# Half expert before full expert: the order of two expert phases in a mixture-of-experts decoder kernel

## The chip, the cores and the metric

The kernel runs on one core of a Trainium2 chip. The metric is the device time of one execution in microseconds (us).

## What is computed

The program is a two-layer decoder trunk on 256 tokens of width 1024 in float32. Each layer has a mixer (retention, sliding-window attention and a convolution behind one input and one output projection); layer 0 then has a dense SwiGLU, layer 1 a mixture of 8 experts with hidden width 3584, of which each token uses two:

```python
def moe(h, w_router, w_gate, w_up, w_down):
    t = h.reshape(B * S, D)
    logits = (t @ w_router).astype(jnp.float32)
    top_vals, top_idx = lax.top_k(logits, TOP_K)
    weights = jax.nn.softmax(top_vals, axis=-1)
    gates = jnp.sum(one_hot(top_idx, N_EXPERTS) * weights[..., None], axis=1)
    for e in range(N_EXPERTS):
        y = y + gates[:, e:e + 1] * (silu(t @ w_gate[e]) * (t @ w_up[e])) @ w_down[e]
```

All eight experts' weights are read from memory once: 8 x 42 units of 1 MB.

## The kernel before

The mixer, dense and routing stages end at about 429 us. Only the expert stage behind them is touched by the change.

**Tiling.** The experts are sorted by how many tokens they have and taken in four pairs: a *full* expert with 128 token slots, and a *half* expert with 64. An expert has seven steps of 512 hidden columns, so there are 28 steps (`STEPS`), and `n, i = s // EC, s % EC` are the pair and the step within it. A step has six units of 128 x 2048 floats (1 MB): units 0 to 3 hold gate and up columns, units 4 and 5 the rows of the down projection. Units 4 and 5 of step s-1 are worked off within step s (`step_units`, line 54): the order is 0, 4, 5, 1, 2, 3, and in the first step of a later pair 0, 1, 4, 5, 2, 3. In what follows F(s) is the full phase of step s on all engines, with its six units, and H(s) the half phase. Before, the order is F(0) H(0) F(1) H(1) and so on.

**Loads.** `PLAN` (line 74) is the order of all 336 units. SyncE (lines 430 to 453) issues it two units at a time, 2 MB in one transfer, into a ring of ten slots in `raw` and `raw_more`. Before it issues pair m it waits until the unit nine places earlier has left its slot: a full unit leaves when VectorE has split it (`lo_done`), a half unit when TensorE has multiplied it (`half_used`).

**A full unit** is split into two parts, w_hi by ScalarE (`expert_hi`, line 766) and w_lo by VectorE (`expert_lo`, line 1261), in three slots (`SPLIT`); then TensorE multiplies it in 12 matmuls (`times_full`, lines 1721 and 1727). **A half unit** goes to TensorE as it lands, in 8 matmuls (`times_half`, lines 1741 and 1746).

**Between the steps.** After F(s), ScalarE applies silu (`act_full`, line 791), VectorE multiplies by up (`hid_full`, line 1275), TensorE transposes the result at the head of F(s+1) (`turn_full`, line 1756), ScalarE rounds it (`round_full`, line 785) and VectorE makes the rest (`rest_full`, line 1269). F(s+1)'s units 4 and 5 of step s wait for that rest. The half side has the like: `act_half_gate` (line 802), `hid_of_half` (line 1279), `turn_half` (line 1762), `copy_half` (line 795).

**Once per pair.** `turn_gates` stands behind the full phase of i = 2. In steps i = 3 to 6 of the first three pairs TensorE gathers the tokens of the next pair, one quarter per step (`gather`, line 1704, 8 matmuls), and ScalarE and VectorE round it into `t_hi`, `t_half` and `t_lo` (`round_x`, `rest_x`); with i = 3 also `slot_gates` (line 1778). In the step i = 1 of later pairs the finished pair is scattered back into the residual, a `scatter` ahead of each of units 1, 2, 3 and one behind (lines 1786 and 1794), which VectorE adds to x (line 1284).

**The order on each engine is written out by hand.** ScalarE before (line 819): round_full(s-1), units 2 to 5 in order of F(s), act_full(s), the once-per-pair work with `round_x`, copy_half(s-1), *the first two units of F(s+1)*, act_half_gate(s). VectorE (line 1306) has the same order. TensorE (line 1818): turn_full, six full units, gather, turn_half, six half units. So two units of the next full phase are split while TensorE works on the half phase, ahead of act_half_gate and round_full.

Of the kernel before, what the change touches and what calls it, by code (L numbers as in the profile page):

```python
# [14 lines left out]
ACT = mybir.ActivationFunctionType  # L15
# [24 lines left out]
EC = FE // 512  # L40
# [6 lines left out]
FULL, HALF = "full", "half"  # L47
PAIRS = NE // 2
STEPS = PAIRS * EC
# [4 lines left out]
def step_units(s):  # L54

    if s == STEPS:
        return [(s - 1, 4), (s - 1, 5)]
    if s == 0:
        return [(s, b) for b in range(4)]
    if s % EC == 0:  # L60
        return [(s, 0), (s, 1), (s - 1, 4), (s - 1, 5), (s, 2), (s, 3)]
    return [(s, 0), (s - 1, 4), (s - 1, 5), (s, 1), (s, 2), (s, 3)]


def expert_units():

    units = [u for s in range(EC) for u in step_units(s)]
    return units + [(EC - 1, 4), (EC - 1, 5)]


UNITS = expert_units()


def expert_plan():

    plan = [(role, *u) for s in range(STEPS) for role in (FULL, HALF) for u in step_units(s)]
    down = {role: [(role, *u) for u in step_units(STEPS)] for role in (FULL, HALF)}
    return plan[:-2] + down[FULL] + plan[-2:] + down[HALF]

# [61 lines left out]
def trunk(nc, t_in, out):  # L141
    ctx = ExitStack()
    with ctx:
# [172 lines left out]

        FINAL_BANKS = (0, 1, 3, 7)
        X_BANKS = (2, 3, 5, 7)

        def split_hi(act, c, turn):  # L320
            act.wait_ge(raw_loaded[c % RAW], 16 * (turn + (c // RAW + 1)))
# [278 lines left out]
        def _(act):  # L600
# [165 lines left out]
            def expert_hi(s, block):  # L766

                c, m = full_unit(s, block), AT[FULL, s, block]
                act.wait_ge(*expert_loaded(m))
                act.wait_ge(multiplied, c - SPLIT + 1)  # L770
                act.activation(w_hi[:, c % SPLIT, :], raw_slot(m), ACT.Copy).then_inc(hi_done, 1)  # L771

            def round_x(n, q, b):
                act.wait_ge(x_gathered, 4 * n + q + 1)
                for i in range(2):
                    k = 2 * q + i
                    scale = gain_cols[:, 3 * KD + k:3 * KD + k + 1]
                    act.activation(t_hi[:, k, (n % 2) * P:(n % 2 + 1) * P], bank[b][:, i * 192:i * 192 + 128], ACT.Copy,
                                   scale=scale).then_inc(x_hi, 1)
                    act.activation(t_half[:, n % 2, k, :], bank[b][:, i * 192 + 128:(i + 1) * 192], ACT.Copy,  # L780
                                   scale=scale).then_inc(x_half, 1)

            def round_full(s):
                act.wait_ge(full_turned, s + 1)
                act.activation(act_hi[:, :], bank[2][:, :], ACT.Copy).then_inc(full_hi, 1)
# [16 lines left out]
                act.activation(gact_half[64:128, :], bank[7][0:64, :], ACT.Silu).then_inc(half_acted, 1)  # L802

            for q in range(4):
                round_x(0, q, FINAL_BANKS[q])
            for u in step_units(0)[:2]:
                expert_hi(*u)
# [11 lines left out]
            for s in range(STEPS):  # L819
                n, i = s // EC, s % EC  # L820
                if s:
                    round_full(s - 1)
                for u in step_units(s)[2:]:
                    expert_hi(*u)
                if s and i == 0:
                    copy_full(s - 1)
                act_full(s)
                if i == 2:
                    act.wait_ge(g_turned, n + 1)
                    act.activation(pick_gt[:, :], bank[3][:, :], ACT.Copy).then_inc(g_copied, 1)  # L830
                if i == 3:
                    act.wait_ge(slot_gates_made, n + 1)
                    act.activation(gate_slot, bank[3][:, 384:386], ACT.Copy).then_inc(slots_gated, 1)
                if i > 2 and n + 1 < PAIRS:
                    round_x(n + 1, i - 3, 3)
                if s:
                    copy_half(s - 1)
                if s + 1 == STEPS:
                    round_full(s)
                for u in step_units(s + 1)[:2]:  # L840
                    expert_hi(*u)
                act_half_gate(s)
                if s and i == 0:
                    copy_y_half(s - 1)
            copy_half(STEPS - 1)
            copy_full(STEPS - 1)
            copy_y_half(STEPS - 1)
# [54 lines left out]
        def _(dve):  # L902
# [331 lines left out]
                                             op1=ALU.subtract).then_inc(x_lo, 1)  # L1234

            for q in range(4):
                rest_x(0, q, FINAL_BANKS[q])

            def list_those_over():
                room = const_ap("room8")  # L1240
# [45 lines left out]
            for u in step_units(0)[:2]:  # L1286
                expert_lo(*u)
# [18 lines left out]
            for s in range(STEPS):  # L1306
# [4 lines left out]
                for m, u in enumerate(step_units(s)[2:]):  # L1311
                    expert_lo(*u)
                    if adds and m:
                        add_scattered(n - 1, m - 1, 3)
                if s == 0:
                    list_those_over()
                if s and i == 0:
                    rest_y_full(s - 1)
                hid_full(s)
                if adds:  # L1320
                    add_scattered(n - 1, 3, 3)
                if i > 2 and n + 1 < PAIRS:
                    rest_x(n + 1, i - 3, 3)
                if s + 1 == STEPS:
                    rest_full(s)
                for u in step_units(s + 1)[:2]:
                    expert_lo(*u)
                hid_of_half(s)
                if s and i == 0:
                    rest_y_half(s - 1)  # L1330
            rest_y_full(STEPS - 1)
            rest_y_half(STEPS - 1)

# [53 lines left out]
        def _(pe):  # L1387
# [363 lines left out]
            def turn_full(s):  # L1751
                pe.wait_ge(full_hid, s + 1)
                if s:
                    pe.wait_ge(half_copied, s)
# [59 lines left out]

            pe.wait_ge(h_normed, 8)
            for q in range(4):
                gather(0, q, FINAL_BANKS[q])
            for s in range(STEPS):
# [21 lines left out]
                if i > 2 and n + 1 < PAIRS:  # L1840
                    if i == 3:
                        pe.wait_ge(g_copied, n + 1)
                    else:
                        pe.wait_ge(x_lo, 8 * (n + 1) + 2 * (i - 3))
                        pe.wait_ge(x_half, 8 * (n + 1) + 2 * (i - 3))
                    gather(n + 1, i - 3, 3)
                if i == 3:
                    pe.wait_ge(g_copied, n + 1)
                    slot_gates(n)
                if s:  # L1850
                    turn_half(s - 1)
                if i == 0:
                    pe.wait_ge(x_half, 8 * n + 8)
                for u in step_units(s):
                    if u == (s - 1, 4):
                        pe.wait_ge(half_copied, s)
                        if n and i == 1:
                            pe.wait_ge(y_half_rest, n)
                    if u == (STEPS - 1, 1):
                        turn_full(STEPS - 1)  # L1860
                    times_half(*u)

            pe.wait_ge(full_lo, STEPS)
            for u in step_units(STEPS):
# [90 lines left out]
```

## Time and profile before

| what | us |
|---|---|
| median of 3 executions (lowest, highest) | 1289.53 (1288.88, 1293.9) |
| profiled execution, time | 1291.8 |
| profiled execution, span | 1290.0 |
| TensorE busy in the span | 1250.1 |
| VectorE busy | 757.2 |
| ScalarE busy | 606.2 |
| expert stage, first load issued to first scatter of the last pair | 428.25 to 1275.77 |

The span runs from the first to the last instruction of the profiled execution. TensorE's busy time is made of modelled ends, since matmuls are pipelined, so a stretch that is called busy can hide a small gap; the granted clock is in another column. Waits are inferred from semaphores.

### The profile page before, as it was taken

What the parts mean: (1) busy time and instruction counts of PE and PEld (TensorE: products, weight loads), DVE (VectorE), ACT (ScalarE), POOL (GpSimd) and SP (SyncE); (2) the same over time, 40 slices, a digit from 0 to 9 for tenths busy, and PEclk for the clock granted to TensorE, in tenths of its full rate; (3) what the DMA queues carried; (4) which work ended last, traced back from release to release, by engine and by line L of the source; (5) the groups of instructions that cost most, each with busy time, mean ns of one, the idle gap of its engine ahead of it and who ended that gap; (6) DMA issues with size and microseconds to landing.
All of it is one profiled execution on the core that took longest, in us unless ns stands there. A gap on an engine that the chain in (4) does not pass through costs nothing.

```text
span 1290.0 us, 16396 instructions
## 1 busy us (share of the span) xinstructions
PE 1250.1 (97%) x6709; PEld 902.6 (70%) x6713; DVE 757.2 (59%) x733; ACT 606.2 (47%) x657; POOL 84.0 (7%) x94
## 2 busy tenths in 40 slices
PE   8999999998999799999999999999999999999996
PEld 6977999997988665666665666656566666666653
DVE  5996454455995664555565555555455556555544
ACT  5465434434463544544553544444444555444443
POOL 2510000000430200000000000000000000000000
PEclk9999999999999799999999999999999999999999
DMA  9623555552500699999999999999999999999992
GB/s 373 207 89 120 187 183 195 173 188 98 198 1 1 289 423 428 428 428 425 430 427 415 423 427 424 425 428 427 409 422 423 424 427 429 402 425 426 427 429 104
DMA packets 36453, 419.44 MB, mean 325 GB/s; under 512 B 5818, under 2 KB 6048, under 8 KB 7200
## 3 DMA queue, kind: packets, MB, share of 16 engines
q1 hardware_dynamic: 36384, 418.49, 79.1%
q8 instruction: 47, 0.77, 0.2%
q14 instruction: 22, 0.18, 0.0%
HBM read 417.43 MB, written 1.05 MB: 324 GB/s over the span
## 4 chain that ended last, share of the span: by engine, by line
PE 82%; DMA 8%; DVE 7%; ACT 2%; issue 1%; SPq 0%; POOL 0%; POOLq 0%; DVEq 0%; ACTq 0%
PE bank L1721 20%; PE bank L1741 13%; PE bank L1440 12%; PE bank L1727 10%; PE bank L1746 6%; DMA raw<-in_experts 5%; PE bank L1648 5%; PE bank L1426 4%; PE bank L1521 3%; DVE w_lo L1264 2%; DMA raw_more<-in_experts 2%; PE bank L1704 1%; ACT w_hi L771 1%; PE bank L1756 1%; PE bank L1762 1%
## 5 line engine op out<-in xcount | busy, mean ns | idle before, releaser
L1264 DVE TENSOR_TENSOR w_lo<-raw,w_hi 128x2048 fp32r<-128x2048 f32 x106 | 241.1, 2292 | 116.0 <-ACT w_hi L771 115.5
L771 ACT ACTIVATE w_hi<-raw 128x2048 fp32r<-128x2048 f32 x106 | 200.8, 1913 | 102.8 <-DMA raw<-in_experts 62.3
L1721 PE MATMUL bank<-w_hi,t_hi 128*128 128x512 f32 x448 | 181.4, 405 | 8.1 <-DVE w_lo L1264 8.1
L1264 DVE TENSOR_TENSOR w_lo<-raw_more,w_hi 128x2048 fp32r<-128x2048 f32 x62 | 141.0, 2291 | 69.4 <-ACT w_hi L771 69.1
L328 DVE TENSOR_TENSOR w_lo<-raw,w_hi 128x2048 fp32r<-128x2048 f32 x59 | 137.8, 2339 | 74.0 <-ACT w_hi L324 74.0
L1721 PE MATMUL bank<-w_lo,t_hi 128*128 128x512 f32 x448 | 178.0, 397 | 0.0
L1721 PE MATMUL bank<-w_hi,t_lo 128*128 128x512 f32 x448 | 177.8, 397 | 0.0
L771 ACT ACTIVATE w_hi<-raw_more 128x2048 fp32r<-128x2048 f32 x62 | 117.5, 1913 | 55.7 <-DMA raw_more<-in_experts 34.0
L324 ACT ACTIVATE w_hi<-raw 128x2048 fp32r<-128x2048 f32 x59 | 112.8, 1914 | 51.8 <-PE bank L1648 31.3
L1440 PE MATMUL bank<-t_hi,w_hi 128*128 128x256 f32 x416 | 118.8, 286 | 5.1 <-DVE t_lo L954 5.1
L1741 PE MATMUL bank<-raw,t_half 128*64 128x512 f32 x528 | 120.6, 595 | 0.0
L1440 PE MATMUL bank<-t_lo,w_hi 128*128 128x256 f32 x416 | 117.9, 283 | 0.0
L1440 PE MATMUL bank<-t_hi,w_lo 128*128 128x256 f32 x416 | 117.8, 283 | 0.0
L1721 PEld LDWEIGHTS bank<-w_hi,t_hi 128*128 128x128 f32 x448 | 85.1, 190 | 30.7 <-issue 8.9
L791 ACT ACTIVATE gact<-bank 128x512 f32<-128x512 f32 x28 | 16.7, 597 | 183.5 <-PE bank L1721 183.5
L1721 PEld LDWEIGHTS bank<-w_hi,t_lo 128*128 128x128 f32 x448 | 85.1, 190 | 20.1
L1721 PEld LDWEIGHTS bank<-w_lo,t_hi 128*128 128x128 f32 x448 | 85.2, 190 | 18.6
L1727 PE MATMUL bank<-w_hi,act_hi 128*128 128x512 f32 x224 | 89.2, 398 | 1.7 <-DVE act_lo L1269 1.7
L1727 PE MATMUL bank<-w_hi,act_lo 128*128 128x512 f32 x224 | 88.4, 395 | 0.0
L1727 PE MATMUL bank<-w_lo,act_hi 128*128 128x512 f32 x224 | 88.4, 395 | 0.0
L1275 DVE TENSOR_TENSOR hid<-gact,bank 128x512 f32<-128x512 f32 x28 | 19.3, 688 | 117.8 <-ACT gact L791 117.8
L1741 PE MATMUL bank<-raw_more,t_half 128*64 128x512 f32 x368 | 84.3, 595 | 0.0
(270 smaller groups left out, 1932.4 us busy)
## 6 DMA issues: line engine op xcount, KB each, us to landing
raw<-in_experts SPq DMA_DIRECT2D x101, 2048.0 KB, 14.1
raw_more<-in_experts SPq DMA_DIRECT2D x66, 2048.0 KB, 14.3
raw<-in_w_in SPq DMA_DIRECT2D x18, 1024.0 KB, 6.0
raw<-in_ffn_w_gate SPq DMA_DIRECT2D x11, 1024.0 KB, 4.9
raw<-in_ffn_w_up SPq DMA_DIRECT2D x11, 1024.0 KB, 4.8
raw<-in_ffn_w_down SPq DMA_DIRECT2D x11, 1024.0 KB, 4.9
raw<-in_w_out SPq DMA_DIRECT2D x8, 1024.0 KB, 4.9
raw<-in_experts SPq DMA_DIRECT2D x2, 1024.0 KB, 6.2
```

The source lines that it names most:

```text
L324: act.activation(w_hi[:, c % SPLIT, :], raw[:, c % RAW, :], ACT.Copy).then_inc(hi_done, 1)
L328: dve.tensor_tensor(w_lo[:, c % SPLIT, :], raw[:, c % RAW, :], w_hi[:, c % SPLIT, :].bitcast(F32), ALU.subtract).then_inc(lo_done, 1)
L771: act.activation(w_hi[:, c % SPLIT, :], raw_slot(m), ACT.Copy).then_inc(hi_done, 1)
L1264: dve.tensor_tensor(w_lo[:, c % SPLIT, :], raw_slot(AT[FULL, s, block]), w_hi[:, c % SPLIT, :].bitcast(F32), ALU.subtract).then_inc(lo_don ...
L1426: ins = pe.matmul(dst[:, t * 256:(t + 1) * 256], (t_hi, t_lo)[a][:, k, t * P:(t + 1) * P], w[b][:, k, :], start=(k == 0 and (a, b) == (0, 0)),
L1440: ins = pe.matmul(dst[:, i * 256:(i + 1) * 256], w[b][:, k, i * P:(i + 1) * P], (t_hi, t_lo)[a][:, k, :], start=(k == 0 and (a, b) == (0, 0)),
L1521: ins = pe.matmul(bank[b][:, :], (t_hi, t_lo)[u][:, k, t * P:(t + 1) * P], w[v][:, f, i * 512:(i + 1) * 512], start=(q == 0 and f == 0 and ...
L1648: ins = pe.matmul(bank[4 + 2 * t + i][:, :], (act_hi, act_lo)[a][:, f * 256 + t * P:f * 256 + (t + 1) * P], w[b][:, f, i * 512:(i + 1) * 5 ...
L1721: ins = pe.matmul(bank[i][:, :], t, w[b][:, k, i, :], start=(block == 0 and k == 0 and (a, b) == (0, 0)), stop=(block == 3 and k == 1 and ...
L1727: ins = pe.matmul(bank[4 + i][:, :], t, w[b][:, k, i, :], start=(first and f == 0 and (a, b) == (0, 0)), stop=(last and f == 3 and (a, b) ...
L1741: ins = pe.matmul(bank[7][out_half, :], t_half[:, s // EC % 2, 2 * block + k, :], w[:, k, i, :], start=(block == 0 and k == 0), stop=(bloc ...
L1746: ins = pe.matmul(bank[6][out_half, :], act_half[:, f, :], w[:, k, i, :], start=(s % EC == 0 and f == 0), stop=(s % EC == EC - 1 and f == ...
```

## The change

In every step but the last, the half phase comes first: in the load order, on ScalarE, on VectorE and on TensorE. The last step keeps F(27) H(27). The new sequence is H(0) F(0) H(1) F(1) ... H(26) F(26) F(27) H(27).

- ScalarE and VectorE take *three* units of F(s) ahead of act_half_gate(s) and hid_of_half(s), and the other three behind round_full(s-1) and rest_full(s-1). For F(27) it is two, taken ahead of act_full(26).
- TensorE's gather for the next pair moves from behind F(s) to behind its first unit, and slot_gates with it; ScalarE's and VectorE's share of it moves to between round_full / rest_full and the fourth unit.
- The first gather uses other PSUM banks, so that bank 7 is free for H(0).
- The scatter keeps its place among the full units, and turn_gates its place behind the full phase.

```diff
+def roles(s):
+    return (HALF, FULL) if s < STEPS - 1 else (FULL, HALF)
...
-    plan = [(role, *u) for s in range(STEPS) for role in (FULL, HALF) for u in step_units(s)]
+    plan = [(role, *u) for s in range(STEPS) for role in roles(s) for u in step_units(s)]
...
+        FIRST_BANKS = (0, 1, 3, 5)
...
+            for s in range(STEPS - 1):
+                n, i = s // EC, s % EC
                 if s:
                     copy_half(s - 1)
-                for u in step_units(s + 1)[:2]:
+                for u in step_units(s)[:3]:
                     expert_hi(*u)
                 act_half_gate(s)
+                if s:
+                    if i == 0:
+                        copy_y_half(s - 1)
+                    round_full(s - 1)
+                pair_gates(s)
+                for u in step_units(s)[3:]:
+                    expert_hi(*u)
                 if s and i == 0:
+                    copy_full(s - 1)
+                if s + 2 == STEPS:
+                    for u in step_units(s + 1)[:2]:
+                        expert_hi(*u)
+                act_full(s)
...
+            for s in range(STEPS - 1):
+                for u in step_units(s)[:3]:
+                    expert_lo(*u)
+                hid_of_half(s)
                 if s:
+                    if i == 0:
+                        rest_y_half(s - 1)
                     rest_full(s - 1)
+                if i > 2 and n + 1 < PAIRS:
+                    rest_x(n + 1, i - 3, 3)
+                for m, u in enumerate(step_units(s)[3:]):
                     expert_lo(*u)
...
+            def full_phase(s, copies):
                 if s:
-                    turn_full(s - 1)
+                    turn_full(s - 1, copies)
...
                     times_full(*u)
+                    if m == 0 and i > 2 and n + 1 < PAIRS:
+                        if i > 3:
+                            pe.wait_ge(x_lo, 8 * (n + 1) + 2 * (i - 3))
+                            pe.wait_ge(x_half, 8 * (n + 1) + 2 * (i - 3))
+                        else:
+                            pe.wait_ge(g_copied, n + 1)
+                        gather(n + 1, i - 3, 3)
+                    if m == 0 and i == 3:
+                        pe.wait_ge(g_copied, n + 1)
+                        slot_gates(n)
...
+            for s in range(STEPS - 1):
+                half_phase(s)
+                full_phase(s, s)
+            full_phase(STEPS - 1, STEPS - 2)
+            half_phase(STEPS - 1)
```

## Rows read from the trace of the kernel before

**Rows 1.** The page's busy time by engine.

```profile
PE 1250.1 (97%) x6709; PEld 902.6 (70%) x6713; DVE 757.2 (59%) x733; ACT 606.2 (47%) x657; POOL 84.0 (7%) x94
```

**Rows 2.** Windows of 5 us: busy PE, PEld, DVE, ACT, POOL; PEclk, DMA share, GB/s.

```profile
500.00:505.00 5.00, 5.00 (x23) 4.05 (x22) 4.01 (x3) 3.21 (x2) 0.00 (x0) 1.00 1.02 433
...
1115.00:1120.00 5.00, 5.00 (x26) 1.58 (x22) 2.79 (x2) 0.07 (x1) 0.00 (x0) 1.00 0.89 351
```

**Rows 3.** TensorE's waits from 440 us to the end (total, times, longest).

```profile
PE bank L1721 <- DVE w_lo L1264: 8.1, 3, 5.3
PE bank L1727 <- DVE act_lo L1269: 1.7, 4, 0.6
```

**Rows 4.** The chain that ended last: step 5 on TensorE, and two scatter units.

```profile
582.17 2.79 PE bank L1721 x12
...
590.54 8.36 PE bank L1721 x36
598.90 1.30 PE bank L1704 x8
600.59 1.87 PE bank L1741 x8
...
611.63 2.79 PE bank L1721 x12
...
679.43 2.98 PE bank L1721 x12
683.55 3.00 PE bank L1721 x12
```

**Rows 5.** The chain of waits from 1195 us on: the head of F(27).

```profile
1231.73 1.92 ACT w_hi L771
...
1233.67 4.49 DVE w_lo L1264 x2
...
1238.20 0.69 DVE gact_half L1279
...
1238.92 0.70 DVE act_lo L1269
...
1239.67 5.85 PE bank L1727 x24
```

**Rows 6.** ScalarE in order of time: the splits of first pairs, and what ended its idle time.

```profile
487.57 3.71 ACT L771 ACTIVATE w_hi<-raw 128x2048 fp32r<-128x2048 f32 x2 [8.07 <-DMA raw<-in_experts]
...
516.93 3.71 ACT L771 ACTIVATE w_hi<-raw 128x2048 fp32r<-128x2048 f32 x2 [5.12 <-DMA raw<-in_experts]
...
1201.35 3.72 ACT L771 ACTIVATE w_hi<-raw_more 128x2048 fp32r<-128x2048 f32 x2 [4.97 <-DMA raw_more<-in_experts]
```

**Rows 7.** TensorE in order of time: first matmuls of F(0), F(2) and F(26)'s down part.

```profile
440.68 0.73 PE L1721 MATMUL bank<-w_hi,t_hi 128*128 128x512 f32 x1 [5.34 <-DVE w_lo L1264]
...
491.86 0.77 PE L1721 MATMUL bank<-w_hi,t_hi 128*128 128x512 f32 x1 [1.84 <-DVE w_lo L1264]
492.42 0.63 PE L1721 MATMUL bank<-w_lo,t_hi 128*128 128x512 f32 x1
492.85 0.63 PE L1721 MATMUL bank<-w_hi,t_lo 128*128 128x512 f32 x1
...
496.31 0.39 PE L1727 MATMUL bank<-w_hi,act_hi 128*128 128x512 f32 x1
...
1209.52 0.40 PE L1727 MATMUL bank<-w_hi,act_hi 128*128 128x512 f32 x1
```

**Rows 8.** ScalarE and VectorE: a gathered quarter behind F(4); behind F(26).

```profile
570.78 0.37 ACT L778 ACTIVATE t_hi<-bank,gain_cols 128x128 fp32r<-128x128 f32 x1 [0.70 <-PE bank L1704]
...
571.49 0.32 ACT L780 ACTIVATE t_half<-bank,gain_cols 128x64 f32<-128x64 f32 x1
...
1223.67 0.60 ACT L791 ACTIVATE gact<-bank 128x512 f32<-128x512 f32 x1 [6.39 <-PE bank L1721]
...
1224.30 0.69 DVE L1275 TENSOR_TENSOR hid<-gact,bank 128x512 f32<-128x512 f32 x1 [4.69 <-ACT gact L791]
```

More of the change, by code:

```diff
@@ L804, in _ @@
             for q in range(4):
-                round_x(0, q, FINAL_BANKS[q])
-            for u in step_units(0)[:2]:
-                expert_hi(*u)
+                round_x(0, q, FIRST_BANKS[q])
             def copy_full(s):
@@ L817, in copy_y_half, with pair_gates @@
                 act.activation(y_half[:, :], bank[6][:, :], ACT.Copy, scale=gate_slot[:, 1:2]).then_inc(y_half_hi, 1)
-            for s in range(STEPS):
+            def pair_gates(s):
                 n, i = s // EC, s % EC
[L821 to L830, printed above, removed]
                 if i == 3:
@@ L835, in _ @@
                     round_x(n + 1, i - 3, 3)
+            for s in range(STEPS - 1):
+                n, i = s // EC, s % EC
                 if s:
                     copy_half(s - 1)
-                if s + 1 == STEPS:
-                    round_full(s)
-                for u in step_units(s + 1)[:2]:
+                for u in step_units(s)[:3]:
                     expert_hi(*u)
                 act_half_gate(s)
-                if s and i == 0:
-                    copy_y_half(s - 1)
+                if s:
[5 more added lines that the diff above has]
+                    expert_hi(*u)
+                if s and i == 0:
+                    copy_full(s - 1)
[3 more added lines that the diff above has]
+                act_full(s)
+                if i == 2:
+                    act.wait_ge(g_turned, n + 1)
+                    act.activation(pick_gt[:, :], bank[3][:, :], ACT.Copy).then_inc(g_copied, 1)
+            round_full(STEPS - 2)
+            for u in step_units(STEPS - 1)[2:]:
+                expert_hi(*u)
+            act_full(STEPS - 1)
+            copy_half(STEPS - 2)
+            round_full(STEPS - 1)
+            for u in step_units(STEPS):
+                expert_hi(*u)
+            act_half_gate(STEPS - 1)
             copy_half(STEPS - 1)
@@ L1236, in _ @@
             for q in range(4):
-                rest_x(0, q, FINAL_BANKS[q])
+                rest_x(0, q, FIRST_BANKS[q])
             def list_those_over():
@@ L1304, in rest_y_half @@
                                          op1=ALU.subtract).then_inc(y_half_rest, 1)
-            for s in range(STEPS):
+            for s in range(STEPS - 1):
                 n, i = s // EC, s % EC
                 adds = n and i == 1
+                for u in step_units(s)[:3]:
+                    expert_lo(*u)
+                hid_of_half(s)
                 if s:
+                    if i == 0:
+                        rest_y_half(s - 1)
                     rest_full(s - 1)
-                for m, u in enumerate(step_units(s)[2:]):
+                if i > 2 and n + 1 < PAIRS:
+                    rest_x(n + 1, i - 3, 3)
+                for m, u in enumerate(step_units(s)[3:]):
                     expert_lo(*u)
-                    if adds and m:
-                        add_scattered(n - 1, m - 1, 3)
+                    if adds:
+                        add_scattered(n - 1, m, 3)
                 if s == 0:
@@ L1318, in _ @@
                     rest_y_full(s - 1)
+                if s + 2 == STEPS:
+                    for u in step_units(s + 1)[:2]:
+                        expert_lo(*u)
                 hid_full(s)
@@ L1321, in _ @@
                     add_scattered(n - 1, 3, 3)
[L1322 to L1330, printed above, removed]
+            rest_full(STEPS - 2)
+            for u in step_units(STEPS - 1)[2:]:
+                expert_lo(*u)
+            hid_full(STEPS - 1)
+            rest_full(STEPS - 1)
+            for u in step_units(STEPS):
+                expert_lo(*u)
+            hid_of_half(STEPS - 1)
             rest_y_full(STEPS - 1)
@@ L1749, in times_half, with turn_full @@
                 ins.then_inc(half_used, 1)
-            def turn_full(s):
+            def turn_full(s, copies):
                 pe.wait_ge(full_hid, s + 1)
-                if s:
-                    pe.wait_ge(half_copied, s)
+                pe.wait_ge(half_copied, copies)
                 for k in range(4):
@@ L1816, in _ @@
             for q in range(4):
-                gather(0, q, FINAL_BANKS[q])
-            for s in range(STEPS):
+                gather(0, q, FIRST_BANKS[q])
+            def full_phase(s, copies):
                 n, i = s // EC, s % EC
@@ L1839, in _, with half_phase @@
                     turn_gates()
[L1840 to L1849, printed above, removed]
+            def half_phase(s):
+                n, i = s // EC, s % EC
                 if s:
@@ L1859, in _ @@
                     if u == (STEPS - 1, 1):
-                        turn_full(STEPS - 1)
+                        turn_full(STEPS - 1, STEPS - 1)
                     times_half(*u)
+            for s in range(STEPS - 1):
[3 more added lines that the diff above has]
+            half_phase(STEPS - 1)
             pe.wait_ge(full_lo, STEPS)
```

2 lines of the change are left out of this document (removed).

## The prediction

> **What bounds the kernel now.** I read the busy times first [rows 1]: TensorE is busy 97% of the span, and ScalarE and VectorE at most 59%. The windows [rows 2] show a second full resource: in the expert stage the loads run at about 430 GB/s with all DMA engines busy, and fall only in a few windows (351 GB/s at 1115 us, behind a scatter step). So two resources are nearly full together, and what decides is how they are phased. TensorE's waits [rows 3] say how little is left to win: behind the start (440.68 us, the longest wait, 5.3) it waits 2.8 us for w_lo, of which 1.84 at F(2) [rows 7], and 1.7 for act_lo.
>
> The chain [rows 4] gives the step on TensorE: F(5) starts at 582.17 and F(6) at 611.63, 29.46 us, of which the gather is 1.30 (598.90). A step without a gather is thus 28.16 us, and a half phase with both transposes' gaps 611.63 - 600.20 = 11.4 us, of which turn_full is 0.6 and H with turn_half 10.84. The loads of a step take longer: the first pairs of F(2) and F(3) land at 487.57 and 516.93 [rows 6], which ended ScalarE's idle time,, 29.36 us apart, 4.89 per pair and 14.68 per phase. So a plain step gains 1.2 us on the loads, a gather step loses 0.1, and a scatter step loses about 3.6 (four scatters, each some 1.2: two units stand 4.12 us apart instead of 2.79) [rows 4].
>
> What happens when TensorE has caught up is in the chain of F(27) [rows 5]. Call T the landing of the first pair of a full phase. At T = 1231.73 ScalarE splits two units; VectorE has them by 1238.16; then come hid_of_half (0.69) and rest_full (0.70), and at 1239.67 TensorE starts the down part: T + 7.94. I call this distance the lag, and 7.94 is its lower bound. It is 8.7 at F(2) (496.31 - 487.57) and 8.2 at F(26) (1209.52 - 1201.35) [rows 6, 7]. So the order now runs near its bound with waits of tenths.
>
> **The change, part by part.** The number of matmuls, splits and transfers is the same, at no cost.
>
> *Three units ahead of hid_of_half.* The third unit belongs to the second pair, which lands at T + 4.9. ScalarE, in order, splits it by T + 6.8 (1.92), VectorE by T + 9.1 (4.49 / 2 with its gap) [rows 5]; behind that, and no longer after two units, stand hid_of_half and rest_full: 0.69 + 0.70 and gaps, T + 10.6. What is queued behind it is the transposed hidden of the step before, and TensorE waits for that after its first full unit. Even if the second pair were there at T, VectorE's own three splits (T + 1.92 + 3 x 2.25 + 1.4) end at T + 10.1. The lower bound of the lag rises from 7.94 to 10.6. The other side of the coin is that a raw slot comes free some 4 us earlier; no load is late for want of such a slot outside the scatter steps, so I count nothing for it, and bound it by the dips below.
>
> By the Trainium skill (DMA: Bandwidth & Descriptors, "Two DMAs through the same engine are not ordered"), descriptors of one queue start in order but are pipelined and nothing orders the 16 engines, so the second pair could come in close to the first. Here the landings stand 4.9 us apart on average; by that rule the bound would be the 10.1 above and the sum some 3 us less at the most.
>
> *The start.* Order and rate of the bytes stay; F(2)'s first pair is six units later, so it lands at 487.57 + 14.68 = 502.25, and F(2)'s down part starts at 502.25 + 10.6 = 512.85. The kernel before is there at 496.31 without H(2); with H(2) added (10.84) it would be 507.15. **+5.7 us.** That H(0) needs no split and can start when t_half is made, at about 436.5 rather than 440.68 [rows 7], gives 4.2 us to TensorE, but is taken back at F(2), because landings decide there: 0 (bounds -4.2 and 0).
>
> *Later waits at the bound.* From F(2) on the lag goes 10.6, then in F(3) - 1.2 + 0.5 (turn_gates) + 1.3 + 0.8 (gather and slot_gates now stand ahead of the down part) = 12.0, and stays so through F(6). F(7) and F(8) have no gather: 12.1 - 2.4 = 9.7, under 10.6, a wait of 0.9. The same at F(15) and F(22): 2.7 together. After the last scatter the lag is held near 11 by the ring (a half unit that is used late is loaded late), then F(25) 9.8 and F(26) 9.4: waits of 0.8 and 1.2. **+4.7 us.** Saved are the waits of now behind F(2): 8.1 - 5.3 - 1.84 = 1.0 and 1.7 - 0.4 (the share ahead of F(2)) = 1.3, **-2.3 us.**
>
> *F(26) directly ahead of F(27).* Now a half phase of 10.45 us hides silu, product and transpose. Without it TensorE ends F(26) and waits for silu (0.60) and the product (0.69), 1223.67 to 1224.99, with gaps [rows 8]: **+1.4 us.** Two units of F(27) are split ahead of act_full(26); they need slots that F(26) frees two units before its end, so they cost nothing. TensorE is then late against F(27)'s loads, which are cover from there on; the end behind F(27) is unchanged.
>
> *The gather.* TensorE's 1.30 us are the same. ScalarE's four roundings take 1.03 us (570.78 to 571.81) [rows 8] and VectorE's two 0.6, and they now stand ahead of the fourth unit's split. Counted from the end of the gather: ScalarE 0.05 + 1.03 + 1.92, VectorE 2.3, 5.3 us; TensorE has two units before it, 5.58. Cover 0.3, with i = 3 (slot_gates' copy) 0.1. I take 0; if it is gone, up to 0.5 in each of 12 steps. Below nothing it can't go, since no wait hangs on a gather now.
>
> *Loads.* With a lag higher by 2 at the three scatters each can dip by another 1 to 2 us; that is the other face of the waits above and not added.
>
> **Sum:** 5.7 + 4.7 - 2.3 + 1.4 = +9.5 us. The profiled execution took 1291.8 (span 1290.0 and 1.8 around it), so 1301.3 against it; the median of before is 2.3 lower, 1289.53, so **1299.0 us** (+0.74%).
>
> **The rivals.** *A, the third unit costs nothing at the end:* if slots are full and landings early, so that only the phase of landings at the start counts (502.25 + 7.94 = 510.2 against 507.15, +3.0) and the join of F(26) and F(27) (+1.4), less 2.3 of old waits that stay or go: +2 to +4.4, 1292 to 1294. For it speaks that waits for act_lo are small now (0.6 at most) [rows 3]; against, that VectorE's three splits alone take longer than the bound now. A little of this side is also the case that the order makes no difference.
>
> *B, it gets faster:* TensorE bounds throughout, as its 97% suggests, and then the 4.2 us of the earlier start stay, the 1.84 us wait at F(2) and its slow matmuls (1.6) go, and the third split unit frees slots early enough to end dips as that of 1115 us: -4.2 - 1.8 - 1.6 = -7.6, 1282. It decides at F(2): if the down part of F(2) starts before 507.15, this holds. Against it is row 487.57: ScalarE idled 8.07 us for the landing, and half units are used in 10.45 / 6 = 1.74 us each but land every 2.45, so with the half phase first TensorE is ahead of the loads even more.
>
> *C, the clock falls:* after the wait of 1.84 us at F(2) the matmuls stand 0.43 us apart instead of 0.23 [rows 7] at the lower clock level, for about eight of them: 1.6 us. After the wait of 0.96 at F(27) they did not. At the start I expect two waits over 3 us, at F(1), and six of about 1 us later. If all were followed by such a stretch, 8 x 1.6 = 13 us more, 1312; half of that 1305. The Trainium skill (TensorE: Matmul & The Clock Gate, Part 1) says that throttled is the default and activity releases it, which would favour this; the 0.96 us row does not.
>
> **How the numbers follow.** My forecast has 0.48, A 0.29, B 0.12, C 0.11. No change is within 0.5%, 6.4 us, about what a measurement of this kernel can tell. The forecast's own bounds are +5.5 (landings together, small waits) and +15.5 (gathers uncovered), so a little of it falls under 0.5%, and some of A above. Slower 0.58, same 0.30, faster 0.12. The range goes from 1287 (into the gap between A and B) to 1305 (forecast's bound and half of C).
>
> **What would show it.** In the profile after: the down part of F(2) at about 513 us, of F(1) at about 483; TensorE's waits for act_lo grown from 1.7 us to over 8, most of them about 1 us in F(8), F(15), F(22), F(25), F(26) and 3 in F(1); a gap of 2 us between F(26) and F(27) with silu and product in it; no waits for w_lo at the fourth unit of gather steps. A total of waits as small as now, or F(2)'s down part before 507, would prove me wrong.

## The result and the profile after

The changed kernel takes 1309.98 us (median of 4 executions, 1305.44 to 1313.87) against 1289.99 for the kernel before: a ratio of 1.0145, 95% interval 1.0119 to 1.0171. Run again later it took 1307.22 against 1290.92, a ratio of 1.0144 (1.0115 to 1.0172). So it is slower by some 1.4%, 16 to 20 us, where +9.5 was forecast; its profiled execution took 1305.44, 13.6 us more than the profiled one of before.

The page's busy times answer to [rows 1]: TensorE's work is the same, 1249.7 against 1250.1 us, in a longer span.

```profile
PE 1249.7 (96%) x6713; PEld 900.6 (69%) x6713; DVE 756.3 (58%) x733; ACT 607.0 (47%) x657; POOL 80.4 (6%) x94
```

TensorE's waits from 436 us on (total, times, longest) answer to [rows 3]:

```profile
PE bank L1753 <- DVE act_lo L1288: 10.2, 7, 2.1
PE bank L1747 <- DVE w_lo L1283: 8.3, 2, 6.5
PE bank L1781 <- DVE hid L1294: 2.2, 1, 2.2
```

The waits for act_lo have grown from 1.7 us in four to 10.2 in seven, and a wait for hid is new: the join of F(26) and F(27). The two waits for w_lo are at F(0), 6.5 us, and at F(1), 1.8, both ahead of F(2), where landings decide.

One of these waits in full, that of F(8): ScalarE, VectorE, then TensorE in order of time. They answer to [rows 5, 6].

```profile
678.45 3.71 ACT L777 ACTIVATE w_hi<-raw_more 128x2048 fp32r<-128x2048 f32 x2 [4.71 <-DMA raw_more<-in_experts]
683.36 1.92 ACT L777 ACTIVATE w_hi<-raw 128x2048 fp32r<-128x2048 f32 x1 [1.20 <-DMA raw<-in_experts]
685.30 0.59 ACT L808 ACTIVATE gact_half<-bank 64x512 f32<-64x512 f32 x1
```

```profile
685.31 2.29 DVE L1283 TENSOR_TENSOR w_lo<-raw,w_hi 128x2048 fp32r<-128x2048 f32 x1 [0.43 <-ACT w_hi L777]
687.64 0.69 DVE L1298 TENSOR_TENSOR gact_half<-gact_half,bank 64x512 f32<-64x512 f32 x1
688.36 0.69 DVE L1288 TENSOR_TENSOR act_lo<-bank,act_hi 128x512 fp32r<-128x512 f32 x1
```

```profile
686.66 0.40 PE L1747 MATMUL bank<-w_hi,t_lo 128*128 128x512 f32 x1
689.11 0.50 PE L1753 MATMUL bank<-w_hi,act_hi 128*128 128x512 f32 x1 [2.05 <-DVE act_lo L1288]
```

T, the landing of the first pair, is 678.45; the third unit lands at T + 4.9 (683.36), and the down part starts at T + 10.66. The forecast's bound was 10.6. TensorE had done the first unit by 687.06, at T + 8.6, and waits 2.05 us.

The windows (as in [rows 2]) show the loads behind the scatters: 128 and 190 GB/s where the worst window of before, read in the same steps of 5 us, had 331 (the first fence), and a lower granted clock behind the wait at F(22), a mean of 0.66 over full clock and the lower of the two levels, 1.2 GHz. Two more windows of the changed kernel, 390 and 398 GB/s, lie outside the scatter steps; they are used further down.

```profile
1110.00:1115.00 5.00, 5.00 (x26) 1.78 (x26) 2.38 (x3) 4.03 (x3) 0.00 (x0) 1.00 0.88 331
```

```profile
590.00:595.00 5.00, 5.00 (x26) 1.70 (x24) 4.30 (x2) 3.84 (x3) 0.00 (x0) 1.00 1.01 390
650.00:655.00 5.00, 5.00 (x26) 1.58 (x22) 4.49 (x2) 3.84 (x3) 0.00 (x0) 1.00 0.99 398
710.00:715.00 5.00, 5.00 (x26) 1.67 (x24) 4.08 (x2) 4.59 (x3) 0.00 (x0) 1.00 0.47 128
920.00:925.00 5.00, 5.00 (x26) 1.72 (x24) 3.33 (x3) 5.00 (x4) 0.00 (x0) 1.00 0.55 190
1110.00:1115.00 5.00, 4.12 (x11) 3.27 (x12) 3.09 (x3) 1.05 (x1) 0.00 (x0) 0.66 1.00 426
```

To place the 13.6 us, I read the start of each full phase's down part from TensorE's order of time, in five kernels' profiled executions (us; e1, e2 and e6 are below):

```
phase   before   changed     e1        e2        e6
F(2)    496.31   511.29    509.50    496.77    510.09
F(8)    672.45   689.11    687.20    676.84    687.75
F(22)  1090.58  1110.88   1104.94   1102.26   1105.59
F(27)  1239.67  1253.32   1245.29   1254.45   1243.42
```

Up to F(2) the changed order has done one half phase more (10.84), and from F(22) to F(27) one less. With that:
- Start: 511.29 - (496.31 + 10.84) = +4.1. The first expert load was issued 1.5 us earlier in this execution (426.73 against 428.25), so the change itself costs 5.7.
- F(2) to F(22): 599.6 against 594.3, +5.3. TensorE's waits in this stretch (those that end at F(8), F(15) and F(22)) grew by 5.05 us, so they are nearly all of it.
- F(22) to F(27): 142.4 + 10.84 = 153.3 against 149.1, +4.2: the waits at F(25), F(26) and the join are 2.3 more than the two waits of before in that stretch, and the stretch at the lower clock costs 1.5 (F(22) to F(23) took 34.76 us, where F(8) to F(9) took 33.22).

They add to 13.6, the difference of the two profiled executions. The median lies above this: 1309.98 and, repeated, 1307.22.

### The profile page after: what moved, and what is told of

Same layout as the page of the kernel before. It is cut to its first block, busy times and chain, and to the rows that moved or that the text cites. A ratio compares the mean times of both kernels' runs of the same rounds, so it can differ in the third digit from the quotient of the medians.

```text
span 1303.7 us, 16401 instructions
## 1 busy us (share of the span) xinstructions
PE 1249.7 (96%) x6713; PEld 900.6 (69%) x6713; DVE 756.3 (58%) x733; ACT 607.0 (47%) x657; POOL 80.4 (6%) x94
## 4 chain that ended last, share of the span: by engine, by line
PE 78%; DMA 9%; DVE 7%; ACT 3%; issue 1%; SPq 0%; POOL 0%; POOLq 0%; DVEq 0%; ACTq 0%
PE bank L1747 19%; PE bank L1466 12%; PE bank L1753 12%; PE bank L1767 11%; PE bank L1772 6%; PE bank L1674 5%; DMA raw_more<-in_experts 4%; DMA raw<-in_experts 4%; PE bank L1452 4%; PE bank L1547 3%; DVE w_lo L1283 3%; ACT w_hi L777 2%; PE bank L1730 1%; PE bank L1781 1%; PE bank L1819 1%
## 5 line engine op out<-in xcount | busy, mean ns | idle before, releaser
L1283 DVE TENSOR_TENSOR w_lo<-raw,w_hi 128x2048 fp32r<-128x2048 f32 x102 | 231.6, 2290 | 124.7 <-ACT w_hi L777 124.6
L777 ACT ACTIVATE w_hi<-raw 128x2048 fp32r<-128x2048 f32 x102 | 193.4, 1913 | 117.3 <-DMA raw<-in_experts 76.8
L1283 DVE TENSOR_TENSOR w_lo<-raw_more,w_hi 128x2048 fp32r<-128x2048 f32 x66 | 150.2, 2290 | 76.7 <-ACT w_hi L777 76.7
L334 DVE TENSOR_TENSOR w_lo<-raw,w_hi 128x2048 fp32r<-128x2048 f32 x59 | 138.0, 2343 | 74.9 <-ACT w_hi L330 74.9
L777 ACT ACTIVATE w_hi<-raw_more 128x2048 fp32r<-128x2048 f32 x66 | 125.3, 1913 | 77.0 <-DMA raw_more<-in_experts 44.5
L330 ACT ACTIVATE w_hi<-raw 128x2048 fp32r<-128x2048 f32 x59 | 112.8, 1915 | 52.5 <-PE bank L1674 31.3
L1767 PE MATMUL bank<-raw,t_half 128*64 128x512 f32 x552 | 125.9, 595 | 1.8 <-ACT t_half L786 1.1
L1747 PEld LDWEIGHTS bank<-w_hi,t_hi 128*128 128x128 f32 x448 | 85.0, 190 | 31.7 <-issue 10.6
L1753 PE MATMUL bank<-w_hi,act_hi 128*128 128x512 f32 x224 | 91.5, 408 | 10.2 <-DVE act_lo L1288 10.2
L797 ACT ACTIVATE gact<-bank 128x512 f32<-128x512 f32 x28 | 16.7, 597 | 179.1 <-PE bank L1747 179.1
L1767 PEld LDWEIGHTS bank<-raw,t_half 128*64 128x64 f32 x552 | 38.1, 137 | 73.1 <-issue 69.1
```

What stands on the lines that cost most here:

```text
L330: act.activation(w_hi[:, c % SPLIT, :], raw[:, c % RAW, :], ACT.Copy).then_inc(hi_done, 1)
L334: dve.tensor_tensor(w_lo[:, c % SPLIT, :], raw[:, c % RAW, :], w_hi[:, c % SPLIT, :].bitcast(F32), ALU.subtract).then_inc(lo_done, 1)
L1283: dve.tensor_tensor(w_lo[:, c % SPLIT, :], raw_slot(AT[FULL, s, block]), w_hi[:, c % SPLIT, :].bitcast(F32), ALU.subtract).then_inc(lo_don ...
L1747: ins = pe.matmul(bank[i][:, :], t, w[b][:, k, i, :], start=(block == 0 and k == 0 and (a, b) == (0, 0)), stop=(block == 3 and k == 1 and ...
L1753: ins = pe.matmul(bank[4 + i][:, :], t, w[b][:, k, i, :], start=(first and f == 0 and (a, b) == (0, 0)), stop=(last and f == 3 and (a, b) ...
L1767: ins = pe.matmul(bank[7][out_half, :], t_half[:, s // EC % 2, 2 * block + k, :], w[:, k, i, :], start=(block == 0 and k == 0), stop=(bloc ...
```

## The experiments

All times are medians, and each stands beside the kernel before as run together with it. Two theories were put against each other. **P:** the third unit split ahead of hid_of_half raises the bound of the lag and is most of the loss. **Q:** the order of the phases itself costs. Beside them **R:** the gather's roundings ahead of the fourth unit; **S:** the clock that falls behind the waits.

**e1, two units ahead.** The changed kernel with the third unit's split behind round_full and rest_full:

```diff
-                for u in step_units(s)[:3]:
+                for u in step_units(s)[:2]:
                     expert_hi(*u)
...
                     round_full(s - 1)
+                expert_hi(*step_units(s)[2])
                 pair_gates(s)
```

and the same for expert_lo on VectorE.

> The changed kernel with one thing taken back: ScalarE and VectorE split only two units of F(s) ahead of act_half_gate and hid_of_half, and the third behind round_full and rest_full (still ahead of the gather's rounding). Order of loads and phases as changed. Theory P (the third unit is most of the loss): the lower bound of the lag returns from 10.6 to 7.9, the waits for act_lo of about 1.9 us at F(1), F(2), F(8), F(15), F(22) and 0.8 at F(25), F(26), 10.2 in all, fall under 4, and with them the deeper dips of the loads; what stays is the join of F(26) and F(27) (2.2) and half the start: 1293 to 1298, some 12 us under the changed kernel. Theory Q (the order of the phases itself costs, by landing later than TensorE wants them): the waits move to w_lo at the same places and the time stays within 4 us of the changed kernel, 1304 to 1310.

Measured: 1296.84, ratio to before 1.0045 (1.003 to 1.0059). The waits for act_lo all but vanish:

```profile
PE bank L1749 <- DVE w_lo L1284: 8.5, 3, 5.5
PE bank L1783 <- DVE hid L1295: 2.2, 1, 2.2
PE bank L1769 <- DMA raw<-in_experts: 2.1, 1, 2.1
PE bank L1755 <- DVE act_lo L1289: 0.8, 2, 0.6
```

Taking one split out from ahead of hid_of_half gives back 10.4 us of the 16.3 (against the repeated 1307.22). P holds, as to the larger part; 6.2 us over before are left to the order. In this profiled execution the down part starts at T + 7.93 at F(2) and T + 7.95 at F(8), so the bound is back at 7.94.

**e2, three units ahead in the kernel before.** The one part alone, all else as before:

```diff
-                for u in step_units(s + 1)[:2]:
+                for u in step_units(s + 1)[:3]:
                     expert_hi(*u)
                 act_half_gate(s)
...
```

The other units of the step, and VectorE's order, follow suit.

> The kernel before, with the one part added alone: three units of F(s+1) are split ahead of act_half_gate(s) and hid_of_half(s) instead of two. Order of loads and phases as before. Theory P: the same waits for act_lo as in the changed kernel appear at F(2), F(8), F(15), F(22), F(25) to F(27), 8 to 12 us together, and the time is 1297 to 1303. Theory Q: within 3 us of before, 1287 to 1293, as TensorE has its slack in the lag. A price in between splits the loss in proportion.

Measured: 1307.29 against 1290.63, ratio 1.013 (1.0114 to 1.0145). Without any change of order the third unit costs 16.7 us, more than P said, and as much as the whole change.

```profile
PE bank L1727 <- DVE act_lo L1269: 15.1, 11, 2.9
```

```profile
700.00:705.00 5.00, 5.00 (x26) 1.72 (x24) 4.84 (x3) 3.73 (x3) 0.00 (x0) 1.00 0.50 141
910.00:915.00 5.00, 5.00 (x26) 1.78 (x26) 3.34 (x4) 3.98 (x3) 0.00 (x0) 1.00 0.49 167
```

The first fence is TensorE's waits, 1.7 us before; the second has windows behind two scatters. A wait at F(8) makes H(8) late, its slots are filled late (141 GB/s), and so the next landings, and with them the next bound, are late too. From the first pair of F(8) to that of F(15) it takes 213.7 us here and 208.8 before: what TensorE loses at a bound isn't won back by the loads. The lower clock has a share in this: the profiled execution is 14.9 us over that of before, its waits in all are 10.6 more (15.1 + 5.3 for 1.7 + 8.1), and the window at 675 us, behind the wait at F(8), has a granted clock of 0.76, where before had full clock in every window from 500 us to the last steps. The prices of the parts don't add up: 16.7 for the third unit alone, 6.2 for the order alone, 16.3 for both.

**e3, the gather back behind the full phase.**

```diff
-                pair_gates(s)
                 for u in step_units(s)[3:]:
                     expert_hi(*u)
...
                     act.activation(pick_gt[:, :], bank[3][:, :], ACT.Copy).then_inc(g_copied, 1)
+                pair_gates(s)
```

and likewise gather and slot_gates on TensorE, rest_x on VectorE.

> The changed kernel with the gather, slot_gates and their roundings back behind the last full unit, as before the change. Theory P holds that the gather's new place is a help, since its 1.3 us cover the wait for act_lo of 10.6: undone, waits of about 0.5 to 1.3 us appear in the steps F(3) to F(6) and their like, and at H(7), H(14), H(21) one of 0.7 for t_half: 3 to 10 us slower than the changed kernel, 1311 to 1320. Theory R (the gather's roundings ahead of the fourth unit cost time): 2 to 6 us faster than the changed kernel.

Measured: 1308.49, against 1307.22 and 1309.98 for the changed kernel: no difference that can be told. Both expectations miss: neither 3 to 10 us slower nor 2 to 6 faster. The waits behind 490 us are 7.8 us for act_lo in nine places and 2.2 for t_half in three, where the changed kernel has 8.5 for act_lo: the gather's place only moves waits about.

```profile
PE bank L1753 <- DVE act_lo L1288: 7.8, 9, 1.6
PE bank L1767 <- ACT t_half L786: 2.2, 3, 0.7
```

**e4, filler matmuls in the waits.** Zeros into the free bank 3, behind the first unit of seven full phases, and six more ahead of F(27):

```diff
+            FILL = {1: 6, 2: 6, 8: 6, 15: 6, 22: 6, 25: 3, 26: 3}
...
                     times_full(*u)
+                    if m == 0 and s in FILL:
+                        warm(3, FILL[s])
```

> The changed kernel with matmuls of zeros added where TensorE waits: six behind the first unit of F(1), F(2), F(8), F(15), F(22) and ahead of F(27)'s transpose, three in F(25) and F(26), 0.22 us each and into a bank that is free. They add no result. Theory S (the clock falls behind the waits, and does so more often in the executions over 1307 us): with TensorE active in the waits the mean granted clock is back at 0.987, slow stretches as that at 1111 us are gone, the spread of 8 us between executions shrinks, and the median is 3 to 8 us lower than the changed kernel's. Theory P alone: the fillers lie in the waits and change nothing, or add up to 2 us where the wait is shorter than they are.

Measured: 1306.93, four executions between 1305.61 and 1308.06. Beside 1307.22 for the changed kernel (e5) that is no gain, so the 3 to 8 us that S forecast are not there; P's forecast, no change, holds.

**e5, the changed kernel again.**

> The changed kernel, unaltered, beside the other kernels of this call, since its four executions so far spread over 8 us. Theory P (the ledger of its profiled execution, 1305.4, is typical): a median of 1304 to 1308. Theory S (executions with a lower mean clock are as typical): 1308 to 1313, and the slower ones have the lower clock.

Measured: 1307.22, six executions. Time and mean granted clock, the whole list:

```
1303.56 0.988   1305.86 0.987   1306.85 0.986   1307.59 0.986   1312.17 0.982   1317.84 0.977
```

From first to last the clock falls by 0.011 of some 1300 us, 14.3 us, and the time grows by 14.3. So within this series time and clock go together one for one. The first four executions follow less closely (1305.44 at 0.985, 1307.09 at 0.987, 1312.87 at 0.982, 1313.87 at 0.978). The two longest here are what S describes, the other four what P does. That the fall of the clock is the cause and not a companion of longer waits is not shown: no experiment changed the clock of a long execution. The kernel before has 0.985 to 0.990 and 1288.13 to 1294.84 beside it.

**e8, the third split last on VectorE only.** ScalarE keeps its three units ahead, VectorE takes two, hid_of_half, rest_full, and then the third:

```diff
-                for u in step_units(s)[:3]:
+                for u in step_units(s)[:2]:
                     expert_lo(*u)
...
                     rest_full(s - 1)
+                expert_lo(*step_units(s)[2])
```

> The changed kernel, with VectorE taking two units ahead of hid_of_half and rest_full and the third behind them, while ScalarE keeps its three ahead. So ScalarE still waits for the second pair's landing (T + 4.9, and 1.9 + 0.6 + 0.6 behind it), and VectorE's 2.3 us leave the path: the bound falls from 10.6 to about 8.8. Theory P: two thirds of the third unit's price are gone, 1298 to 1302. If the price is the landing that ScalarE waits for and not VectorE's split: 1305 or more.

Measured: 1299.97, ratio 1.0066 (1.0051 to 1.0081). ScalarE and VectorE at F(8):

```profile
677.29 3.71 ACT L777 ACTIVATE w_hi<-raw_more 128x2048 fp32r<-128x2048 f32 x2 [6.17 <-DMA raw_more<-in_experts]
682.20 1.92 ACT L777 ACTIVATE w_hi<-raw 128x2048 fp32r<-128x2048 f32 x1 [1.19 <-DMA raw<-in_experts]
684.14 0.59 ACT L808 ACTIVATE gact_half<-bank 64x512 f32<-64x512 f32 x1
```

```profile
684.76 0.69 DVE L1298 TENSOR_TENSOR gact_half<-gact_half,bank 64x512 f32<-64x512 f32 x1 [1.03 <-ACT gact_half L808]
685.49 0.69 DVE L1288 TENSOR_TENSOR act_lo<-bank,act_hi 128x512 fp32r<-128x512 f32 x1
```

act_lo ends at 686.18, 8.9 us behind T; 8.8 was expected. VectorE's one split is thus worth 7.3 of the 10.4 us, and ScalarE's share, its third split and the landing that it waits for, the other 3.1. This tells the two queues apart: the bound is a sum of what stands ahead of rest_full.

**e6, a shorter join.** In e1, VectorE's split of F(27)'s second unit stands ahead of hid_full(26) until 1239.7; e6 puts it behind:

```diff
-                    for u in step_units(s + 1)[:2]:
-                        expert_lo(*u)
+                    expert_lo(*step_units(s + 1)[0])
                 hid_full(s)
+                if s + 2 == STEPS:
+                    expert_lo(*step_units(s + 1)[1])
```

> The two-unit kernel of the first call, with VectorE's split of F(27)'s second unit moved behind hid_full(26), so that silu's product is not late behind it. Theory P: TensorE's wait between F(26) and F(27) falls from 2.2 to 1.3 us, and the clock does not fall behind it, which it did in that kernel (0.67 at 1240 us): 1 to 2.5 us faster than its 1296.8, so 1294.5 to 1296. Theory Q (what is left over before comes from the start, where landings decide): no change within 0.5 us.

Measured: 1295.08, ratio to before 1.0037 (1.002 to 1.0054). The median is 1.8 us under e1's, but the intervals of the two ratios overlap nearly whole, so a gain in time is not shown. The trace shows the wait: TensorE's falls from 2.20 to 1.41. In e1's profiled execution the clock had fallen behind it; its matmuls, in order of time:

```profile
1241.42 0.39 PE L1749 MATMUL bank<-w_hi,t_lo 128*128 128x512 f32 x1
...
1242.45 0.63 PE L1749 MATMUL bank<-w_hi,t_lo 128*128 128x512 f32 x1
1242.88 0.63 PE L1749 MATMUL bank<-w_hi,t_hi 128*128 128x512 f32 x1
```

They stand 0.43 us apart there, and 0.23 in e6's profiled execution, where the window at 1240 us has the full clock.

**e7, rest first, in the kernel before.** round_full ahead of act_half_gate on ScalarE, rest_full ahead of hid_of_half on VectorE:

```diff
                 for u in step_units(s + 1)[:2]:
                     expert_hi(*u)
+                if s + 1 < STEPS:
+                    round_full(s)
                 act_half_gate(s)
...
```

> The kernel before, with round_full and rest_full taken ahead of act_half_gate and hid_of_half in every step but the last; two units ahead, order of loads and phases as before. Theory P (the bound is the sum of what stands ahead of rest_full on ScalarE and VectorE): the bound of the lag falls by hid_of_half's 0.7, from 7.9 to 7.2, and the small waits for act_lo (0.3, 0.3, 0.5, 0.6) go: 0.5 to 2 us faster than before, 1288.5 to 1290. If landings alone decide (theory Q): no change within 0.5 us of before.

Measured: 1296.25 against 1290.92, slower by 5.3 us by the medians, ratio 1.0036 (1.0024 to 1.0049). The expectation failed. TensorE shows hardly a wait, but most of its steps are 0.1 to 0.3 us longer (F(5) to F(6) 29.73 instead of 29.46), and the scatter steps 0.7 (33.95 instead of 33.25 behind F(8)). ScalarE at F(24), and TensorE:

```profile
1154.37 0.60 ACT L785 ACTIVATE act_hi<-bank 128x512 fp32r<-128x512 f32 x1 [5.17 <-PE bank L1756]
1154.99 0.59 ACT L802 ACTIVATE gact_half<-bank 64x512 f32<-64x512 f32 x1
1155.61 3.72 ACT L771 ACTIVATE w_hi<-raw_more 128x2048 fp32r<-128x2048 f32 x2
```

```profile
1159.52 0.40 PE L1727 MATMUL bank<-w_hi,act_lo 128*128 128x512 f32 x1
1159.91 0.50 PE L1727 MATMUL bank<-w_hi,act_hi 128*128 128x512 f32 x1
```

act_hi needs the transposes, which TensorE issues only behind the half phase; ScalarE used to fill that time with act_half_gate. Now it idles, and the third unit's split starts 1.9 us behind the half phase (1155.61 against 1153.68), where it was 1.1 at F(5) of the kernel before (582.74 against 581.6). The third unit is then 0.16 us late for TensorE: 0.39 between two matmuls that stand 0.23 apart otherwise, too short for the list of waits.

**e12, rest first on VectorE alone.** The same swap without ScalarE's.

> The kernel before, with rest_full ahead of hid_of_half on VectorE alone; ScalarE keeps act_half_gate ahead of round_full. Its predecessor e7 swapped both and was 5 us slower: its round_full waits for the transposes while act_half_gate could run, so the third unit's split starts 0.8 us later and TensorE waits some 0.15 us for it in every step. If that was the reason, the loss is gone here: at most 0.5 us over before, and, as the bound falls from 7.9 to 7.2 at F(2), F(8), F(22), F(27), up to 1.5 us under it, 1289.4 to 1291.4. If VectorE's swap was the reason: 1295 or more again.

Measured: 1289.85 against 1290.28, ratio 0.9991 (0.9979 to 1.0003). The loss of e7 is gone, so it took ScalarE's swap to make it (that swap alone was not tried). A gain is not shown: the time can't be told apart from before.

**e9, e10, e11, fillers elsewhere.** e9 is the kernel before with eight matmuls of zeros ahead of F(2) and four ahead of F(27); e10 is e6 with seven, four and three ahead of the first unit of F(1), F(2) and F(8) (its expectation puts some behind that unit) and five ahead of F(27); e11 is e4 with more (up to twelve in a wait). For instance, e9:

```diff
+                if s in FILL:
+                    warm(3, FILL[s])
                 if i == 0:
                     pe.wait_ge(x_lo, 8 * n + 8)
```

> The kernel before with matmuls of zeros in its two waits for w_lo: eight ahead of F(2), four ahead of F(27), 0.22 us each, into a free bank. Theory S (clock falls behind waits are what spreads the executions): the slow stretch at 491.86 is gone, the lowest clocks of the executions rise, the spread of 5 to 7 us shrinks, and the median is 0 to 2 us under before, 1288.5 to 1291. If the falls come elsewhere: the same spread and median as before.

Measured: 1290.86 against 1290.97, ratio 0.9999 (0.9988 to 1.0011), and the same spread (1288.94 to 1294.54): S misses here. The slow stretch at F(2) is gone in the profiled execution, whose window at 490 us has the full clock where before had 0.69, and the median did not move.

> The two-unit kernel with the short join, with matmuls of zeros ahead of F(1) (seven) and F(27) (five) and behind the first unit... of F(1) (seven), F(2) (four), F(8) (three). What is left over before is, by theory P, the start (2.4 us at F(2) by its predecessor's trace) and the join (1.4). Theory S: with no fall of the clock a median of 1293 to 1295 and a spread under 4 us. If the start and the join were not all: unchanged, 1295 or more.

Measured: 1295.23, as e6; three of nine executions, at clocks of 0.983 and 0.984, are still 3 us over the median.

> The changed kernel with more matmuls of zeros than in the first filler kernel: eight ahead of F(1), twelve behind its first unit, four in F(2), nine in F(8), F(15), F(22) and ahead of F(27), four in F(25) and F(26), so that whole waits are covered. Theory S: no execution over 1309, clocks of 0.987 or more in all, a median of 1303 to 1307, which is what waits and dips cost without the clock. If fillers only add work: 1307 or more, as the waits that they replace are refilled by theirs.

Measured: 1307.15, four executions from 1306.87 to 1309.31, all at 0.987. The waits behind 490 us are down to this,

```profile
PE bank L1753 <- DVE act_lo L1288: 1.0, 2, 0.8
```

and the time is that of e5's median. So fillers take the wait's place and no more, which fits that the time is set by when act_lo comes. They may cut off the longest executions (no execution of e4 or e11 over 1310, against two of six in e5), but eight executions are few to show it, and in e9 and e10 they did not.

## Why the prediction was right and wrong

The direction was right, and so was the mechanism, a higher bound of the lag at which TensorE waits. The size was about half of what it is: 1309.98 lies 11.0 us over the forecast and 5 us over the range.

- *The bound of the lag:* right, and to a tenth: 10.63 to 10.66 at all seven waits for act_lo, for a forecast of 10.6; 8.9 in e8 for 8.8. The second pair landed at T + 4.9 at each of them, so the case of landings close together did not arise.
- *The start:* +5.7 forecast, +5.7 measured when the earlier first load is taken out. The wait for act_lo at F(1) was 1.8 us, where 3 was said; it costs nothing, as landings decide behind it. The earlier start of H(0), at 434.92, came to nothing, as said. Rival B fell at its own test point, F(2): 511.29 against 507.15.
- *Later waits at the bound:* **this is the step that failed, a term of the sum that was mis-sized.** Forecast were 0.9 us at each of F(8), F(15), F(22) and 0.8 and 1.2 at F(25), F(26), together 4.7. Measured: 2.05, 1.93, 1.84, 0.78 and 0.93, together 7.5. The last two were fair. At F(8) TensorE arrived at T + 8.6 and not at T + 9.7. The forecast let the lag stand at 12.1 through the gather steps, and let two undisturbed steps of loads (2 x 29.36 = 58.7 us) run against TensorE. The lag was 12.1 to 12.2 up to F(5), but F(6)'s first pair came 0.8 us late (30.20 us behind F(5)'s), which left 11.5 (630.42 - 618.95), and F(8)'s came 0.8 late again: 59.5 us for the two steps, where TensorE needed 56.6. The windows at 590 and 650 us show these loads, at 390 and 398 GB/s. The forecast had said that outside the scatter steps no load is late for want of a slot, and counted nothing. Waits are small differences between two large, nearly equal rates, and tenths in the rates became whole microseconds in them.
- *Loads, "not added":* not adding them was right, since the waits are nearly all of the 5.3 us from F(2) to F(22), and the first pairs of F(2) and F(22) landed 599.6 us apart instead of 594.4, 5.2 more: it is the same time, seen on the other resource. The size forecast for the dips was too small. From F(8) to F(11) the landings took 93.5 us for an undisturbed 88.1, 5.4 lost, where before lost 2.7 from F(8) to F(12): 2.7 more at that scatter, for a forecast of 1 to 2. e2, without the change of order, lost 7.0 from F(8) to F(12).
- *The join:* +1.4 forecast, 2.19 measured. I costed silu and product, but not what VectorE has ahead of the product: its split of F(27)'s second unit, 0.8 us (e6 takes it away and measures 1.41). "They cost nothing" was said of slots; the queue was missed. This too is a term that was mis-sized, by 0.8.
- *From a profiled execution to the median:* the forecast was 1301.3 for the profiled execution, less 2.3 for the median. Measured were 1305.44 (+4.1) and a median 4.5 above it instead of 2.3 below: 6.8 of the 11.0 us lie here. In the repeat it is 1303.56 profiled and 1307.22, so 6.0 of 8.2. The sum's only term for this was the 2.3 of before, and a single profiled execution can't tell how it comes out.
- *The clock, rival C,* kept out of the sum at a chance of 0.11: one stretch at the lower clock, worth 1.5 us, at F(22) in the profiled execution, none behind F(2) in that of e5; and the executions at 0.977 to 0.982 took 5 to 10 us more. Two of the first four executions are such, so it goes with the first median being 1310 and not 1307. By the Trainium skill (TensorE: Matmul & The Clock Gate, Part 1), throttled is the default and activity releases it. The trace agrees in the stretch behind F(22)'s wait, 0.43 us between matmuls where 0.23 is usual; waits of 2 us at F(8) and F(15) weren't followed by one.
- *The gather:* 0, as forecast, by e3; but both of e3's own expectations, 3 to 10 us slower or 2 to 6 faster, were wrong.
- *Rival A* held that the third unit costs nothing at the end. It fell by e2, where that unit alone cost 16.7 us. The price of the order alone is what comes near A's sum: 6.2 us in e1, for 2 to 4.4.

What the order alone costs is read from e1's trace against that of before: 2.35 us at F(2) (3.5 when its first load, 1.1 us earlier, is taken out), 1.2 from there to F(22), 2.1 behind it, where the join is; only the join was tried by itself (e6). What stays open is what makes the clock fall in some executions and not in others, and why the prices of the two parts don't add up to the whole.

## What to carry to other kernels

Before a split, a copy or a load is moved up on an engine, list what stands behind it on that queue and who waits for that: here one 2.3 us split ahead of a 0.7 us product cost more than all that the new order changed. Where two resources run nearly level, as here with 28.2 us of TensorE against 29.4 of loads in a plain step, a wait at one is handed to the other and back, so its price has to be carried to the next bound; here 4.7 us of forecast waits became 7.5. And a forecast of a median that is built on one profiled execution needs a range for the way from one to the other, here from 2.3 us below the profiled execution to 4.5 above it.

## What the runs showed of the hardware that was not expected

In six executions of one program (e5) the time followed the mean granted clock one for one: 0.011 lower, 14.3 us longer, from 0.988 and 1303.56 to 0.977 and 1317.84. In the first four executions of the same program it did so within some 3 us. Which is cause and which effect no run shows. Matmuls of zeros in TensorE's waits changed no median (1290.86 for 1290.97, 1295.23 for 1295.08, 1307.15 for 1307.22), though in e9 the stretch at the lower clock behind F(2)'s wait was gone with them.
